# One first transfer, grouped pool sums, transposed gates, later mixer steps and a ring of 24 split blocks

## The diff under test

The rings become 28 raw and 24 split blocks. The first weight block, the first two blocks of the transposed x and the small constants come in one transfer, the other six blocks of x in one more ahead of the third weight piece. The large buffers begin at multiples of 256 bytes. The four pool sums of the own rows run first, then the four of the halo, in one accumulation of the bank. The halo gates are transposed whole with the identity and added afterwards on GpSimd, which also takes the subtraction that gives the low part of y_conv. The steps from z to y_conv move behind later splits. At the end the gain and the final scale are applied in one pass for the second half of the columns, and the first half is scaled on ScalarE. TensorE's warm-up has 13 matmuls in place of 10.

```diff
-RELU_LAG = [3] * (CHUNKS - 2) + [2, 1]
+RELU_LAG = [2] + [3] * (CHUNKS - 3) + [2, 1]
...
-RAW_BLOCKS = 32
-SPLIT_BLOCKS = 20
+RAW_BLOCKS = 28
+SPLIT_BLOCKS = 24
 LANDINGS = 12
-X_PARTS = ((0, 2), (2, 4), (4, 8))
+DMA_SCRATCH = 1024
...
-WARM_UPS = 10
+WARM_UPS = 13
...
+REST = (KB - PAIR) * T
+SMALL = N_COLS + KB * HALO
+FRONT = REST + SMALL + PAIR * T
+HEAD = SMALL + PAIR * T + WIDE
...
-    x_t_in = dram("x_t", [P, KB * T])
+    head_in = dram("head", [P, HEAD])
+    x_t_rest_in = dram("x_t_rest", [P, REST])
     halo_in = dram("x_halo", [HALO, D])
-    small_in = dram("small", [P, N_COLS + KB * HALO])
...
-        raw = sb("raw", [P, RAW_BLOCKS * WIDE])
+
+        base = -(-nc.sbuf_base // 32) * 32
+        sb("to_256_bytes", [P, (-base % 256) // 4])
+        assert nc.sbuf_base % 256 == 0
+        front_and_raw = sb("raw", [P, FRONT + RAW_BLOCKS * WIDE])
         w_hi = sb("w_hi", [P, SPLIT_BLOCKS * WIDE], F32R)
         w_lo = sb("w_lo", [P, SPLIT_BLOCKS * WIDE], F32R)
         x = sb("x_rows", [P, D])
...
+        v_halo = sb("v_halo", [2 * HALO, WIDE])
+        mixer = sb("mixer", [P, 8 * WIDE])
+        hid = sb("hid", [P, 2, WIDE])
+        left_hi = sb("left_hi", [P, KB, T], F32R)
+        left_lo = sb("left_lo", [P, KB, T], F32R)
+        assert nc.sbuf_base % 256 == 0
+        zt = sb("zt", [P, JB, LOOK_BACK + T])
+        gate_parts = sb("gate_parts", [P, 2 * JB, 2, LOOK_BACK])
+        gates = sb("gates", [P, 2 * JB, LOOK_BACK])
         sumsq = sb("sumsq", [P, 7])
...
-                if freed_by(n, RAW_BLOCKS):
+                if freed_by(n, RAW_BLOCKS) or n >= LANDINGS:
                     sp.wait_ge(w_lo_ready, max(freed_by(n, RAW_BLOCKS), n - LANDINGS + 1))
                 sp.dma_start(raw[:, in_raw(n)], source(n)).then_inc(raw_landed[n % LANDINGS], 16)
 
-            def load_x_t(part):
-                first, end = X_PARTS[part]
-                sp.dma_start(x_t[:, first:end, :],
-                             x_t_in[:, first * T:end * T].rearrange("p (k t) -> p k t", t=T)).then_inc(x_t_landed[part], 16)
-
-            load(0)
-            load_x_t(0)
+            sp.dma_start(front_and_raw[:, REST:FRONT + WIDE], head_in).then_inc(raw_landed[0], 16)
             load(1)
-            load_x_t(1)
-            load(2)
-            load_x_t(2)
-            for n in range(3, V_END + 3):
+            sp.dma_start(front_and_raw[:, 0:REST], x_t_rest_in).then_inc(x_t_rest_landed, 16)
+            for n in range(2, V_END + 3):
                 load(n)
...
+            pool.wait_ge(gate_parts_ready, 1)
+            nc.gpsimd.tensor_tensor(gates[:, :, :], gate_parts[:, :, 0, :], gate_parts[:, :, 1, :],
+                                    ALU.add).then_inc(gates_ready, 1)
+            pool.wait_ge(gates_ready, 1)
+            nc.gpsimd.tensor_tensor(zt[:, :, 0:LOOK_BACK], gates[:, 0:JB, :], gates[:, JB:, :],
+                                    ALU.mult).then_inc(z_halo_ready, 1)
+            pool.wait_ge(y_hi_ready, 1)
+            nc.gpsimd.tensor_tensor(y_lo[:, 0:JB, :], by_block(y_sb), y_hi[:, 0:JB, :].bitcast(F32),
+                                    ALU.subtract).then_inc(y_ready, 1)
...
-                if n == C_END + 4:
-
+                if n == B_END + 3:
+
+                    act.wait_ge(halo_gates_transposed, 1)
+                    nc.scalar.activation(gate_parts[:, :, :, :], look_back_gates, ACT.Copy).then_inc(gate_parts_ready, 1)
                     act.wait_ge(z_transposed, 1)
                     nc.scalar.activation(zt[:, :, LOOK_BACK:], by_block(psum[BANK_Z][:, :]), ACT.Copy).then_inc(zt_ready, 1)
                     act.wait_ge(zt_ready, 1)
@@ -420,15 +438,13 @@
                     for j in range(JB):
                         nc.scalar.activation(conv[0][:, j, :], zt[:, j, 0:T], ACT.Copy,
                                              scale=cols[:, COL_TAPS + j:COL_TAPS + j + 1]).then_inc(tap0_ready, 1)
-                if n == B_END + 2:
                     act.wait_ge(piece_done, B_END + 1)
                     from_psum(b_sb, BANK_IN["b"], rstd[:, 0:1], b_ready)
-                if n == B_END + 3:
+                if n == B_END + 4:
                     act.wait_ge(y_done, 1)
                     nc.scalar.activation(y_hi[:, 0:JB, :], by_block(y_sb), ACT.Copy).then_inc(y_hi_ready, 1)
...
-            act.wait_ge(scaled, 2)
-            act.dma_start(out[:, wide(1)], result[:, wide(1)]).then_inc(stored, 16)
+            act.wait_ge(gained, 1)
+            act.wait_ge(final_rstd_ready, 1)
+            nc.scalar.activation(result[:, wide(0)], result[:, wide(0)], ACT.Copy, scale=final_rstd[:, :]).then_inc(scaled_first, 1)
+            act.wait_ge(scaled_first, 1)
+            act.dma_start(out[:, wide(0)], result[:, wide(0)]).then_inc(stored, 16)
...
-                if n == C_END + 2:
+                if n == C_END + 3:
 
                     dve.wait_ge(piece_done, C_END + 1)
                     dve.wait_ge(h_ready, 1)
                     nc.vector.scalar_tensor_tensor(z_sb, psum[BANK_IN["c"]][:, :], rstd[:, 0:1], h_sb,
                                                    ALU.mult, ALU.mult).then_inc(z_ready, 1)
-                if n == C_END + 3:
                     dve.wait_ge(pool_hi_ready, JB)
                     for j in range(JB):
                         nc.vector.scalar_tensor_tensor(y_lo[:, JB + j, :], by_block(psum[BANK_POOL][:, :])[:, j, :],
                                                        cols[:, COL_SCALE + j:COL_SCALE + j + 1],
                                                        y_hi[:, JB + j, :].bitcast(F32), ALU.mult,
                                                        ALU.subtract).then_inc(pool_ready, 1)
-
-                    dve.wait_ge(halo_gates_transposed, 1)
-                    nc.vector.tensor_copy(gates[:, :, :], halo_gates[:, JB:, :]).then_inc(gates_ready, 1)
-                    dve.wait_ge(gates_ready, 1)
-                    nc.vector.tensor_tensor(zt[:, :, 0:LOOK_BACK], halo_gates[:, 0:JB, :], gates[:, :, :],
-                                            ALU.mult).then_inc(z_halo_ready, 1)
-                if n == C_END + 4:
+                if n == B_END + 3:
 
                     dve.wait_ge(zt_ready, 1)
...
-                if n == B_END + 3:
                     dve.wait_ge(conv_step, 2 * JB)
                     dve.wait_ge(b_transposed, 1)
                     nc.vector.tensor_tensor(by_block(y_sb), by_block(psum[BANK_B][:, :]), conv[0][:, :, :],
                                             ALU.mult).then_inc(y_done, 1)
-                    dve.wait_ge(y_done, 1)
-                    dve.wait_ge(y_hi_ready, 1)
-                    nc.vector.tensor_tensor(y_lo[:, 0:JB, :], by_block(y_sb), y_hi[:, 0:JB, :].bitcast(F32),
-                                            ALU.subtract).then_inc(y_ready, 1)
...
-                if n == FF1_END[1]:
+                if n == FF1_END[4]:
...
-                dve.wait_ge(added, i + 2)
-                nc.vector.tensor_tensor(result[:, at], x[:, at], gain[:, at], ALU.mult).then_inc(gained, 1)
...
-            dve.wait_ge(gained, 1 + len(QUARTERS))
-            for half in range(NH):
-                nc.vector.tensor_scalar(result[:, wide(half)], result[:, wide(half)], guess[:, 2:3],
-                                        correction[:, 2:3], ALU.mult, ALU.mult).then_inc(scaled, 1)
+            nc.vector.tensor_tensor(final_rstd[:, :], guess[:, 2:3], correction[:, 2:3], ALU.mult).then_inc(final_rstd_ready, 1)
+            dve.wait_ge(final_rstd_ready, 1)
+            dve.wait_ge(gain_ready, 1)
+            nc.vector.scalar_tensor_tensor(result[:, wide(1)], x[:, wide(1)], final_rstd[:, :], gain[:, wide(1)],
+                                           ALU.mult, ALU.mult).then_inc(scaled, 1)
...
-                    nc.tensor.matmul(psum[BANK_U][:, at], v_sb[:, at], bands[:, at], start=True, stop=False)
-                    last = nc.tensor.matmul(psum[BANK_U][:, at], v_halo[:, at], halo_bands[:, at], start=False, stop=True)
+                    nc.tensor.matmul(psum[BANK_U][:, at], v_sb[:, at], bands[:, at], start=g == 0, stop=False)
+                for g in range(GROUPS):
+                    at = slice(g * P, (g + 1) * P)
+                    last = nc.tensor.matmul(psum[BANK_U][:, at], v_halo[:, at], halo_bands[:, at], start=False, stop=g == GROUPS - 1)
                 last.then_inc(u_summed, 1)
...
-                pe.wait_ge(pick_ready, 1)
                 for i, src in enumerate((h_halo, c_halo)):
                     for j in range(JB):
-                        last = nc.tensor.matmul(halo_gates[:, i * JB + j, :], src[:, j * P:(j + 1) * P],
-                                                pick[:, :], start=True, stop=True)
+                        last = nc.tensor.transpose(halo_gates[:, i * JB + j, :], src[:, j * P:(j + 1) * P],
+                                                   ident[0:2 * HALO, 0:2 * HALO])
...
```

(60 more changed lines are left out.)

## The program it belongs to

```python
def reference(x, norm_mix_g, w_in, conv_w, pool_w, pool_scale, w_out,
              norm_mlp_g, w_ff1, w_ff2, norm_final_g):   # x: 1 x 1024 x 1024, f32
    xn = rmsnorm(x, norm_mix_g[0])
    proj = xn @ w_in[0]                        # 1024 -> 2048
    h, gate_b, gate_c, v = split(proj, 4)      # 512 columns each
    z = gate_c * h
    y_conv = gate_b * causal_conv3(z, conv_w[0])
    # four groups of 128 columns, windows 2, 4, 8, 16
    u = trailing_mean(v, window_of_group) - v
    y_pool = (u @ pool_w[0, group]) * pool_scale[0]
    x = x + concat(y_conv, y_pool) @ w_out[0]  # 1024 -> 1024
    xn = rmsnorm(x, norm_mlp_g[0])
    hid = square(relu(xn @ w_ff1[0]))          # 1024 -> 4096
    x = x + hid @ w_ff2[0]                     # 4096 -> 1024
    return rmsnorm(x, norm_final_g)
```

## Baseline

| what | value |
|---|---|
| time, median of 3 runs | 173.71 us (172.9 to 174.09) |
| time of the profiled execution | 172.17 us |
| its span, slowest of 8 cores | 170.3 us |
| spans of the cores | 168.9 to 170.3 us |
| PE (TensorE matmul) busy | 155.2 us (91%) |
| DVE (VectorE) busy | 130.7 us (77%) |
| ACT (ScalarE) busy | 110.4 us (65%) |
| POOL (GpSimd) busy | 10.7 us (6%) |
| DMA | 47.92 MB, mean 281 GB/s |
| granted TensorE clock, 0 to 7, 7 to 13, 13 to 20 us | 1.00, 0.72, 1.00 |
| chain that ended last, largest shares | PE 69%, DVE 10%, issue 9%, ACT 7% |

### One profiled run, no edit

One profiled execution on the slowest core, in us unless ns is written; L12 is line 12 of the kernel. 1 busy time (PEld: TensorE's weight loads), 2 busy tenths in 40 slices (PEclk: granted clock), 3 DMA queues, 4 the chain that ended last, 5 costly groups with the idle time before them and its releaser, 6 DMA issues.

```text
span 170.3 us, 2386 instructions; the slowest of 8 cores (168.9 to 170.3 us)
## 1 busy us (share of the span) xinstructions
PE 155.2 (91%) x704; PEld 123.2 (72%) x704; DVE 130.7 (77%) x131; ACT 110.4 (65%) x119; POOL 10.7 (6%) x26
## 2 busy tenths in 40 slices
PE   6599999799999896998999999999999999999920
PEld 6366888577888664776888888888888888887820
DVE  0358567694667779999997997997978967919962
ACT  3466395878648294995956786887569539269040
POOL 3083005000000000000000000000000000000030
PEclk9969999999999999999999999999999999999985
DMA  5899999999999999999999999999999998100003
GB/s 110 150 360 308 332 339 360 335 345 333 339 356 337 333 350 335 310 337 345 335 343 352 321 354 346 325 331 341 346 346 331 356 337 309 43 0 4 0 0 123
DMA packets 8475, 47.92 MB, mean 281 GB/s; under 512 B 976, under 2 KB 1360, under 8 KB 3472
## 3 DMA queue, kind: packets, MB, share of 16 engines
q1 hardware_dynamic: 8176, 47.42, 83.2%
q10 hardware_dynamic: 288, 0.36, 0.6%
HBM read 47.25 MB, written 0.52 MB: 281 GB/s over the span
## 4 chain that ended last, share of the span: by engine, by line
PE 69%; DVE 10%; issue 9%; ACT 7%; DMA 2%; DVEq 1%; SPq 0%; ACTq 0%
PE bank L702 57%; DVE w_lo L471 4%; ACT w_hi L355 4%; PE bank L738 3%; PE bank L729 2%; PE bank L732 2%; DMA hid<-x_t 2%; PE bank L716 2%; ACT xt_hi L364 1%; PE bank L781 1%; PE bank L763 1%; PE bank L762 1%; DVE meansq L533 1%; DVE mixer L592 1%; DVE x_rows L530 1%
## 5 line engine op out<-in xcount | busy, mean ns | idle before, releaser
L471 DVE TENSOR_TENSOR w_lo<-raw,w_hi 128x2048 fp32r<-128x2048 f32 (+2 forms) x51 | 100.3, 1998 | 11.4 <-ACT w_hi L355 11.0
L355 ACT ACTIVATE w_hi<-raw 128x2048 fp32r<-128x2048 f32 (+2 forms) x51 | 83.5, 1678 | 4.1 <-DMA raw<-weights 4.1
L702 PE MATMUL bank<-w_hi,xt_hi 128*128 128x512 f32 x96 | 28.7, 412 | 1.9 <-ACT w_hi L355 1.6
L702 PE MATMUL bank<-w_lo,xt_hi 128*128 128x512 f32 x96 | 28.0, 404 | 1.2 <-DVE w_lo L471 1.0
L702 PE MATMUL bank<-w_hi,xt_lo 128*128 128x512 f32 x96 | 27.3, 398 | 0.0
L702 PEld LDWEIGHTS bank<-w_lo,xt_hi 128*128 128x128 f32 x96 | 17.8, 189 | 6.8 <-issue 2.9
L702 PEld LDWEIGHTS bank<-w_hi,xt_hi 128*128 128x128 f32 x96 | 17.2, 189 | 6.5 <-issue 3.3
L702 PE MATMUL bank<-w_lo,left_hi 128*128 128x512 f32 x76 | 21.0, 397 | 0.5 <-DVE w_lo L471 0.3
L702 PE MATMUL bank<-w_hi,left_hi 128*128 128x512 f32 x76 | 20.8, 396 | 0.5 <-ACT left_hi L428 0.5
L702 PEld LDWEIGHTS bank<-w_hi,xt_lo 128*128 128x128 f32 x96 | 18.2, 189 | 4.3
L702 PE MATMUL bank<-w_hi,left_lo 128*128 128x512 f32 x76 | 21.0, 398 | 0.0
(11 more groups left out here) (92 smaller groups left out, 106.8 us busy)
## 6 DMA issues: line engine op xcount, KB each, us to landing
raw<-weights SPq DMA_DIRECT2D x39, 1024.0 KB, 14.0
raw<-weights SPq DMA_DIRECT2D x8, 512.0 KB, 10.7
raw<-weights SPq DMA_DIRECT2D x4, 256.0 KB, 9.4
pool_map_head_sb<-pool_map_head SPq DMA_DIRECT2D x1, 288.0 KB, 15.1
hid<-x_t SPq DMA_DIRECT2D x2, 128.0 KB, 5.3
hid<-x_t SPq DMA_DIRECT2D x1, 256.0 KB, 7.6
out<-mixer SPq DMA_DIRECT2D x1, 256.0 KB, 2.4
out<-mixer ACTq DMA_DIRECT2D x1, 256.0 KB, 2.4
```

Of the source, the lines that this page charges most:

```text
L355: nc.scalar.activation(w_hi[:, in_split(n)], raw[:, in_raw(n)], ACT.Copy).then_inc(w_hi_ready, 1)
L471: nc.vector.tensor_tensor(w_lo[:, in_split(n)], raw[:, in_raw(n)], w_hi[:, in_split(n)].bitcast(F32), ALU.subtract).then_inc(w_lo_ready, 1)
L702: done = nc.tensor.matmul(target(p), stationary, moving, start=first and i == 0, stop=last and i == 3 * p.nk - 1)
```

## Timing with the edit

The edit saved 4.5% of the run time.

The changed kernel takes 165.75 us (median of 4 executions, 165.48 to 166.72) beside 173.9 us for the kernel before (median of 4, 172.9 to 174.56): a ratio of 0.955, with a 95% interval of 0.948 to 0.961. That is 8.15 us less, where 5.0 were forecast, and it lies under the forecast range. In the experiments further down cores 0 to 3 of every execution, of the kernel before too, were granted a clock of 0.83 to 0.92 and set the device time (183.6 us for the kernel before and 178.7 for the changed one on the second chip), so there the kernels are compared by the spans of cores 4 to 7, which were granted about 0.98. The two profiled executions differ by 6.5 us of span (170.3 and 163.8 us); the profiled execution of before, at 172.17 us, was quicker than any of its timed ones.

What follows compares the result with a forecast made beforehand. TensorE was taken as full from 78 to 160 us, so only its saved work and the gaps around that stretch count: 1.3 + 0.9 + 2.2 + 0.3 + 0.3 = 5.0 us off 173.7, giving 168.7 us, range 166.6 to 171.6.

Steps and rivals of the forecast that it cites:

- all the gaps: TensorE's idle time in 50 to 66 us (2.1 us) and 66 to 78 us (0.9 us); 2.2 of 3.0 us expected to close.
- the longer split ring: 24 split blocks let ScalarE and VectorE split one piece more before the mixer's steps; part of the 2.2 us.
- the transpose of the gain put off: VectorE's 1.24 us transpose moved out of its full stage, 66 to 78 us; part of the 2.2 us.
- the alignment: Large buffers beginning at multiples of 256 bytes; counted as nothing.
- TensorE's own savings: Less matmul work on TensorE, in two places: 1.3 us and 0.9 us saved.
- the pool sums: Alternating 128-row and 32-row matmuls on TensorE, grouped by shape: about 3.1 us becomes about 1.8, 1.3 us saved.
- the halo gates: Sixteen small TensorE matmuls, 1.87 us, replaced by eight transposes, about 0.95 us: 0.9 us saved.
- The start: One 480 KB transfer brings the first product forward, though the third weight piece queues behind 256 KB more: 0.3 us saved.
- the forecast's case for a slower kernel: Matrix b late by some 2 us, no gaps closed, clock dip moved into a full stretch: about 175 us; chance 0.05.
- The end: A 0.47 us multiply between the two last additions goes and a small multiply comes: 0.3 us saved.
- The wait for b: Matrix b, behind one more split on ScalarE, could hold TensorE for some 2 us inside the first out piece.
- its strongest case against itself: Matrix b holding TensorE inside the first out piece, some 2 us, within the slower outcome of about 175 us.

## Review

### Why it became faster by more than was forecast

TensorE's program has marks that every kernel passes. The stretches between them, in us, read from the timelines of cores 4 to 7:

| kernel | first product behind the row statistics, to the transposes of z | to the first transposes of x | to the first transposes of hidden values | to the first addition of a quarter |
|---|---|---|---|---|
| before | 16.5 | 17.06 | 11.03 | 85.2 |
| before, all large buffers at 256 bytes | 16.3 | 17.01 | 11.03 | 83.8 |
| before, 24 split blocks | 16.5 | 17.06 | 11.03 | 85.2 |
| changed | 13.9 | 14.80 | 10.50 | 84.1 |
| changed, mixer's steps at their old places | 13.9 | 17.41 | 10.52 | 84.1 |
| changed, the weights' rings 128 bytes off | 14.1 | 14.91 | 10.63 | 85.4 |
| changed, 20 split blocks | 13.9 | 14.80 | 10.50 | 84.1 |
| changed, gain transposed early | 13.9 | 14.79 | 11.15 | 83.8 |

Where the clock did not fall within a stretch, the cores of a kernel agree within 0.06 us; a fall made one longer by 1.2 to 2.1 us, and those are left out. So what a part of the change is worth can be read free of the clock.

**The main cause of the gain is that the mixer's steps, from z to y, lie later.** With these steps alone put back at their old places, the changed kernel took 17.41 us in place of 14.80 from the transposes of z to the first ones of x, 2.6 us more, and the same in every other stretch. At the old places y is computed behind a split of VectorE; ScalarE waits 3.16 us for it and only then writes the next high parts, VectorE waits 2.70 us for these, and TensorE 2.10 us for the addition behind that split. The span rose by 2.8 us on a core without a fall of the clock (162.7 to 165.5), and from 163.0 to 167.0 us in the median, where falls of the clock had a part. For all the gaps, 3.0 us of idle time in the old trace, the forecast had 2.2 us; the two stretches of the gaps became 2.8 us shorter, of which the faster matmuls gave 0.25. So the size was about right, but the cause named first for it, the longer split ring, was not, and that the sum came near is luck: in the kernel before, 24 split blocks alone changed no stretch and gave a span of 170.3 us against 170.3, and in the changed kernel 20 blocks in place of 24 changed none (its span of 165.4 us goes with a lower granted clock, 0.963 against 0.983). The other reason given, the transpose of the gain put off, is worth 0.3 us: it saves 0.65 us ahead of the hidden values and gives 0.35 back behind them. The later places were not tried alone in the kernel before.

**The step that failed is the alignment, which was counted as nothing.** It is the term that put the time out of the range: with about 1.4 us added back, an estimate from the spans below, the measured 165.75 would be some 167.2 us, above the lower bound of 166.6. A matmul of 512 columns came every 232.5 ns and now comes every 227.5 ns; 48 of them took 11.18 us and now take 10.92. With every large buffer of the kernel before at a multiple of 256 bytes, and nothing else changed, the pace was the new one and the span fell from 170.05 to 168.65 us. With only the weights' rings of the changed kernel moved 128 bytes off, 48 matmuls took 11.15 us, and the four stretches of the table together became 1.7 us longer. TensorE makes 564 such matmuls (96 and 76 in each of three kinds, and 48 of the halo), so the pace is 564 x 5 ns = 2.8 us of work, and 1.4 to 1.7 us of it reach the end.

**TensorE's own savings were sized well.** For the pool sums 1.3 us were forecast, and the traces show 3.1 - 1.97 = 1.15 us. For the halo gates it was 0.9 us, and the traces show 1.87 - 0.61 = 1.26 us: the eight transposes were priced at about 0.12 us each and took 0.076 us. Both arrived: the stretch up to the transposes of z became 2.6 us shorter, 0.2 of it by the faster matmuls, and stayed so with the mixer's steps at their old places. There 0.35 us of it turned into waiting behind z (17.41 us against 17.06 in the kernel before).

**The start gave nothing.** The forecast had 0.3 us. On the slowest cores the first product with weights came at 7.15 us, before at 6.99. TensorE then waited 1.86 us for the split of the third weight piece, and the clock, which before had been 0.72 over 7 to 13 us, was 1.00 there and 0.76 over 13 to 20 us. That had been part of the forecast's case for a slower kernel. It was not so on all cores: three of eight had the fall at 7 to 13 us before, two had it at 13 to 20 after, so what moves it isn't shown. By 33 us both kernels wait for VectorE's split behind the row statistics, and the product behind it starts at 30.97 to 32.76 us before and 30.89 to 33.14 after, the median of eight cores 32.2 in both.

**The end gave what was forecast**, 0.3 us: 7.65 us from the first quarter's addition to the end, then 7.33, on the slowest cores.

**The wait for b came, and was paid for.** The forecast named as its strongest case against itself that b, behind one more split on ScalarE, would hold TensorE inside the first out piece. It did, for 1.36 us, and the reason was another: GpSimd's product of the halo gates took 2.06 us for 8 elements a row, as it began inside a split of VectorE. In the kernel with the old places this product began after a split had ended and took 0.20 us; there the sum of the gates ahead of it took 1.80 us inside a split, 0.51 us in the changed kernel. The Trainium skill, SBUF — State Buffer, section "SBUF: two separate sides", says that VectorE with two SBUF inputs and a GpSimd operation that reads SBUF take turns at a shared port pair, held for a whole instruction. The traces agree: the 2.06 us end with the split, and GpSimd's subtraction of y, begun inside a split, took 2.76 us in place of the 1.30 it took with the old places, while the split that began before it had ended took 3.07 us in place of 2.28.

**What stays open.** On the slowest cores the stretches add up to the measured 6.5 us between the spans: -0.4 at the start, 2.6, 2.3, 0.5 and 1.1 in those of the table, 0.3 at the end. On cores 4 to 7 of the second chip it was 7.05 us, and 8.15 us between the timed medians. Why the timed difference is 1 us or more above that of the spans wasn't tried. Nor was it measured alone what the earlier ReLU of the first hidden chunk, the earlier transposes of x within the last out piece, the smaller scratch area or the single first transfer are worth.

### What to carry to other kernels

Where an engine is full and another waits, look at the places of the small steps in each engine's program: they were worth more here than either saving on TensorE or the longer ring. Begin both operands of a matmul, the streamed and the loaded one, at multiples of 256 bytes, as the faster pace here needed both, and compare the spacing of a long row of matmuls, not their busy times, to see it. Keep small GpSimd operations that something waits for out of the time of VectorE's long two-input operations, or give them to another engine. To compare kernels whose clock falls at different times, time the stretches between marks that both pass.

### What the runs showed of the hardware that was not expected

- A float32r matmul of 512 columns came every 227.5 ns where both operands began at multiples of 256 bytes, and every 232.5 ns where the weights lay 128 bytes past one (activations at 0), or the activations 160 bytes past one (weights at 0). Which smaller multiple would do was not tried.
- The f32 matmuls of 128 loaded rows and of 32 in turn took 0.41 us for each step of two instructions of one kind; eight of one kind in a row took 0.11 us each with 128 rows and 0.135 us with 32 (0.89 and 1.08 us for eight).
- An f32 matmul of the program shows as two in the trace (16 for the eight of the gates, each of 2 columns, 0.117 us each), a transpose as one (eight of 32 columns, 0.076 us each): the transposes move 16 times the columns and take a third of the time.
- A GpSimd product of 8 elements a row took 0.20 us just after a split of VectorE and 2.06 us when it began during one; a sum of 16 elements a row took 0.51 and 1.80 us.
